# Where VectorE's convolution pieces stand around the weights' low half: reordered pieces, other PSUM banks for the turned results, later outputs

## The chip, the cores and the metric

The kernel runs on one core of a Trainium2 chip. The time is the device time of one execution in microseconds (us); lower is better. The engines are named as in the profile: PE is TensorE (matmuls; PEld its weight loads), DVE is VectorE, ACT is ScalarE, POOL is GpSimd, and SP is the engine that issues most DMAs. Each engine takes its own instructions in the order in which they are written, and they tell each other of finished work by semaphores.

## The reference

One layer of a backbone with three groups of heads over 512 tokens of width 2048, with 256 context tokens ahead of them: a Hyena long convolution of order 2, latent attention and multi-scale pooling, each gated, then the output projection and a norm. What matters here is the big input projection and the two long convolutions:

```
h_l = rmsnorm(x_l, norm_g[l]) * (1.0 + sc) + sh
u_l = h_l @ w_in[l]
...
def hyena_mix(u, lp):
    u = short_conv(u, lp["hy_conv_w"], lp["hy_conv_b"])
    v, x1, x2 = jnp.split(u, 3, axis=-1)
    k_f = hyena_spectrum(L, ...)
    z = x1 * fft_long_conv(v, k_f[:, 0], lp["hy_bias"][0])
    return x2 * fft_long_conv(z, k_f[:, 1], lp["hy_bias"][1])
def fft_long_conv(z, k_f, bias):
    y = irfft(rfft(zf, n=2 * L, axis=1) * k_f, n=2 * L, axis=1)[:, :L]
    return y + zf * bias
```

## The kernel before, in words

All products are made at float32 accuracy from two halves: each operand is cut into a high half (ScalarE copies it to a shorter type) and a low half (VectorE subtracts the high half from the raw value), and three products hi*hi, hi*lo, lo*hi are added up.

The input projection is the main loop. It runs over 68 chunks of weights, n = 0 to 67. A chunk is a tile of 128x1024 that SP loads into `w_raw` (three buffers); ScalarE makes `w_hi` of it (`chunk_high`), VectorE makes `w_lo` (`chunk_low`), and TensorE runs 24 products of 128x512 with it (`half_chunk`, twice 12). In VectorE's program chunk_low(n + 1) stands at the start of turn n of the loop; TensorE's chunk n + 1 waits for it. `w_hi` of chunk n + 1 waits on ScalarE until TensorE is done with chunk n - 1, because there are two buffers of it.

Everything else is written into this loop by hand, by tables of chunk numbers: in turn n each engine gets the pieces whose number comes up. `TF` and `TC` are the turns at which the filter's spectrum and the convolution of order o = 0 and 1 begin: `TC = (9, 25)`, so the first convolution lies in turns 9 to 20 and the second in 25 to 36. A convolution works on two halves of the channels, half 0 and, four turns later, half 1. For each half:
- `turned`: TensorE transposes the signal, ScalarE and VectorE cut it (`zt_hi`, `zt_lo`); `forward` transforms it on TensorE into PSUM banks 2 to 5;
- ScalarE copies half of the result (`odd_parts`, tile `temps`); VectorE makes `quarter_sums`, then `butterflies`, `filtered`, `filtered_sums`, `mirrored` (the product with the filter's spectrum, tiles `temps` and `z_spec`), and `folded`, whose last four operations leave the result in `z_spec`;
- ScalarE makes `g_hi` (`product_high`), VectorE `g_lo` (`product_low`); TensorE's `inverse` multiplies back into banks 6 and 7 (turns TC + 6 and, at the end of the turn, TC + 9), ScalarE copies that to `y_by_time`, and TensorE's `unturned` transposes it one turn later (TC + 7, TC + 10);
- VectorE's `outputs`, two per half, read the transposed result from PSUM, add it to the signal and multiply by the gate.

`neighbour_taps` (VectorE) and `centre` or `last_centre` (ScalarE) are the short convolution of 12 channel tiles; the table `NEIGHBOURS` gives the turn of each. `context_factor`, `context_normed` (VectorE) and `context_shift` (ScalarE) norm three tiles of the context in turns 35 to 37. From turn 39 on, `gate_rows` (VectorE) sums a 16-part product of `w_gate`, whose parts of 1 MB come on the same DMA queue as the chunks' weights.

On VectorE `link` makes an operation signal its end and the next instruction wait for that.

Of the kernel before, what the change touches and what calls it, by code (L numbers as in the profile page):

```python
# [52 lines left out]
NEIGHBOURS = (2, 2, 8, 8, 10, 10, 18, 18, 26, 26, 28, 29)  # L53
# [15 lines left out]
def backbone(nc, mem, t, out):  # L69
# [6 lines left out]
    with ExitStack() as ctx:  # L76
# [526 lines left out]
        def _(eng):  # L603
# [374 lines left out]
            for n in range(4 * B_GROUPS):  # L978
# [34 lines left out]
                if n == TC[1] + 4:  # L1013
                    last_centre()
# [38 lines left out]
                if n == 37:  # L1053
                    for i in range(3):
                        context_shift(i)
# [83 lines left out]
        def _(eng):  # L1139
# [139 lines left out]
            def gate_rows(k):  # L1279

                w = gate_raw[:, (k % 2) * 2048:(k % 2 + 1) * 2048]
                c = silu_c[:, 2 * k:2 * k + 1]
                eng.wait_ge(gate_in[k % 2], 16 * (k // 2) + 16)
                if k == 0:
                    eng.tensor_scalar(gate_acc[:], w, c, None, ALU.mult).then_inc(row_sums, 1)
                else:
                    eng.wait_ge(row_sums, KT + k)
                    eng.scalar_tensor_tensor(out=gate_acc[:], in0=w, scalar=c, in1=gate_acc[:], op0=ALU.mult, op1=ALU.add).then_inc(row_sums, 1)  # L1288
# [120 lines left out]
            def folded(n):  # L1409

                eng.wait_ge(mirror_done, n + 1)
                low_, mirror = backwards(Z, L), backwards(Z, 3 * L)
                eng.tensor_tensor(T[:, 0:2 * L].rearrange("p (x c) -> p x c", x=2), low_, mirror, ALU.add)
                link(eng.tensor_tensor(T[:, 2 * L:4 * L].rearrange("p (x c) -> p x c", x=2), low_, mirror, ALU.subtract))
                for i in range(4):
                    first = quarters(T, 2 * (i // 2) * L, L)
                    second = quarters(T, 3 * L + 256, -L) if i >= 2 else quarters(T, 256, L)
                    eng.tensor_tensor(as2(Z[:, i * L:(i + 1) * L]), first, second, ALU.subtract if i % 2 else ALU.add).then_inc(g_sum, 1)
# [7 lines left out]
            def outputs(o, c):  # L1426
# [6 lines left out]
                y, z = ps[6 + c % 2], u(c)  # L1433
# [173 lines left out]
            for n in range(4 * B_GROUPS):  # L1607
                for o in range(2):
                    if n - TC[o] in (5, 9):
                        product_low(2 * o + (n - TC[o]) // 9)  # L1610
# [28 lines left out]
                for i in range(12):  # L1639
                    if NEIGHBOURS[i] == n and n not in (2, 8):  # L1640
                        neighbour_taps(i)
                for o in range(2):
# [10 lines left out]
                    for half, c in ((0, n - TC[o]), (1, n - TC[o] - 4)):  # L1653
# [3 lines left out]
                        if c == 1:  # L1657
                            quarter_sums(m)
                        if c == 2:
                            butterflies(m)  # L1660
                            filtered(m)
                        if c == 3:
                            filtered_sums(m)
                            mirrored(m)
                        if c == 4:
                            folded(m)
                    if n - TC[o] in UNTURNED:
                        outputs(o, 2 * UNTURNED.index(n - TC[o]))
                        outputs(o, 2 * UNTURNED.index(n - TC[o]) + 1)
                if n == 8:  # L1670
                    neighbour_taps(2)
                    neighbour_taps(3)
                if n == 35:
                    context_factor()
                if n == 36:
                    for i in range(3):
                        context_normed(i)
# [124 lines left out]
        def _(eng):  # L1802
# [146 lines left out]
            def taps(o, l):  # L1949
# [3 lines left out]
                if n:  # L1953
                    eng.wait_ge(taps_mul, n)
                    if l == 0:
                        eng.wait_ge(y_done, 4)
# [9 lines left out]
            def spectrum(o, l):  # L1966
# [4 lines left out]
                if l == 0 and o:  # L1971
                    eng.wait_ge(f_done, 4)
# [64 lines left out]
            def inverse(n):  # L2037
# [4 lines left out]
                if n % 2:  # L2042
                    eng.wait_ge(y_done, 4 * o + 2)
# [17 lines left out]
            def unturned(n):  # L2061

                eng.wait_ge(by_time_done, 2 * n + 2)
                for c in range(2):
                    for times in range(4):
                        a = times % 2 * 256 + c * P
                        mm = eng.transpose(ps[6 + c][:, times * P:(times + 1) * P], by_time[times // 2][:, a:a + P], ident[:])
# [371 lines left out]
```

## Time and profile before

| | |
|---|---|
| median of three runs | 948.12 us (943.9 to 949.07) |
| the profiled execution, its own time | 947.71 us |
| its span, first to last instruction | 945.8 us |
| TensorE busy | 918.8 us, 97% |
| VectorE busy | 636.3 us, 67% |
| ScalarE busy | 399.0 us, 42% |
| mean granted clock of TensorE | 0.997 of full |

The share of busy time is a mean over stages with different limits; which engine is late at a given place is read from the waits and the timeline. An engine's idle time is put down to what ended it. A matmul's row lasts longer than the distance to the next, since matmuls overlap.

### The profile page before, as it was taken

Reading aid. Unit: us, or ns where it says so; the run is one execution under the profiler, and the core shown is the slowest. Engines: PE = TensorE matmul, PEld = TensorE weight load, DVE = VectorE, ACT = ScalarE, POOL = GpSimd, SP = SyncE. Lnnn points to the kernel's source line nnn. Section 1 sums busy time; section 2 is a strip of 40 time slices with the busy share of each in tenths; the row PEclk is TensorE's granted clock in tenths of the full one; section 3 lists DMA queues with packets and bytes.
Section 4 is the critical chain, followed back from the end, with each engine's and each line's share of the span. In section 5 each row is a group of like instructions: output and inputs, shape, how many; then the busy total and the mean of one; then the engine's idle time right before and its main releaser. Section 6 shows DMA issues by size and latency. Waiting matters only on the chain.

```text
span 945.8 us, 12207 instructions
## 1 busy us (share of the span) xinstructions
PE 918.8 (97%) x4866; PEld 761.0 (80%) x4866; DVE 636.3 (67%) x833; ACT 399.0 (42%) x629; POOL 100.0 (11%) x78
## 2 busy tenths in 40 slices
PE   8999999999999999999999999999999999999996
PEld 5677788888778877787778888889898788888885
DVE  5654897789987799855875753877777862414244
ACT  4654666535245352433233433554546451213124
POOL 1222200300003000000005530000000000202020
PEclk9999999999999999999999999999999999999998
DMA  9999933222222212277673251101010145223314
GB/s 368 421 419 415 346 128 101 89 78 101 78 100 89 68 69 88 82 287 258 250 282 113 91 188 56 56 12 56 12 41 16 48 169 230 90 89 111 111 45 178
DMA packets 29685, 137.88 MB, mean 146 GB/s; under 512 B 3739, under 2 KB 4251, under 8 KB 22588
## 3 DMA queue, kind: packets, MB, share of 16 engines
q1 hardware_dynamic: 28864, 136.38, 38.9%
q8 instruction: 39, 0.64, 0.3%
q10 hardware_dynamic: 764, 0.72, 0.3%
q14 instruction: 18, 0.15, 0.0%
HBM read 131.84 MB, written 4.19 MB: 144 GB/s over the span
## 4 chain that ended last, share of the span: by engine, by line
PE 75%; DVE 11%; DMA 7%; issue 3%; ACT 2%; SPq 1%; POOLq 0%; DVEq 0%; ACTq 0%
PE pp L1916 26%; PE pp L2229 18%; PE pp L1946 16%; PE pp L1838 5%; DMA w_raw<-in_wb_dram 4%; DMA ada_raw<-in_w_ada_dram 4%; PE pp L1815 2%; PE pp L2192 2%; PE pp L1846 1%; DVE w_lo L1277 1%; DVE gate_acc L1288 1%; ACT w_hi L720 1%; PE pp L2184 1%; PE pp L2183 1%; DVE softmax_stats L1554 1%
## 5 line engine op out<-in xcount | busy, mean ns | idle before, releaser
L1916 PE MATMUL pp<-h_hi,w_hi 128*128 128x512 f32 x544 | 214.4, 394 | 6.8 <-DVE w_lo L1277 6.7
L1916 PE MATMUL pp<-h_hi,w_lo 128*128 128x512 f32 x544 | 211.9, 390 | 0.0
L1916 PE MATMUL pp<-h_lo,w_hi 128*128 128x512 f32 x544 | 211.9, 389 | 0.0
L1277 DVE TENSOR_TENSOR w_lo<-w_raw,w_hi 128x1024 fp32r<-128x1024 f32 x68 | 88.0, 1294 | 84.4 <-ACT w_hi L720 84.4
L720 ACT ACTIVATE w_hi<-w_raw 128x1024 fp32r<-128x1024 f32 x68 | 71.8, 1056 | 136.5 <-PE pp L1916 88.3
L1916 PEld LDWEIGHTS pp<-h_hi,w_hi 128*128 128x128 f32 x544 | 102.2, 188 | 30.9 <-DVE w_lo L1277 10.2
L1916 PEld LDWEIGHTS pp<-h_hi,w_lo 128*128 128x128 f32 x544 | 102.1, 188 | 21.7
L1916 PEld LDWEIGHTS pp<-h_lo,w_hi 128*128 128x128 f32 x544 | 102.2, 188 | 20.5 <-issue 0.2
L2229 PE MATMUL pp<-wo_hi,m_hi 128*128 128x512 f32 x256 | 100.5, 393 | 0.0
L2229 PE MATMUL pp<-wo_hi,m_lo 128*128 128x512 f32 x256 | 99.6, 389 | 0.0
L2229 PE MATMUL pp<-wo_lo,m_hi 128*128 128x512 f32 x256 | 99.6, 389 | 0.0
L1589 DVE TENSOR_TENSOR wo_lo<-wo_raw,wo_hi 128x2048 fp32r<-128x2048 f32 x16 | 36.7, 2292 | 92.7 <-ACT wo_hi L959 92.7
L959 ACT ACTIVATE wo_hi<-wo_raw 128x2048 fp32r<-128x2048 f32 x16 | 30.6, 1915 | 89.4 <-PE pp L2229 89.4
L2229 PEld LDWEIGHTS pp<-wo_lo,m_hi 128*128 128x128 f32 x256 | 48.1, 188 | 10.5 <-issue 0.5
L2229 PEld LDWEIGHTS pp<-wo_hi,m_hi 128*128 128x128 f32 x256 | 48.1, 188 | 10.2 <-issue 0.5
L2229 PEld LDWEIGHTS pp<-wo_hi,m_lo 128*128 128x128 f32 x256 | 48.0, 188 | 10.1
L595 POOL TENSOR_TENSOR y<-y,gain 128x512 f32<-128x512 f32 x12 | 15.5, 1295 | 337.1 <-ACT out_tmp L966 336.9
L1569 DVE TENSOR_TENSOR pt_lo<-pp,pt_hi 128x768 fp32r<-128x768 f32 x32 | 30.5, 953 | 26.1 <-ACT pt_hi L936 26.0
L936 ACT ACTIVATE pt_hi<-pp 128x768 fp32r<-128x768 f32 x32 | 26.0, 812 | 50.9 <-PE pp L2192 50.9
L928 ACT ACTIVATE U<-pp,softmax_stats 128x768 f32<-128x768 f32 x32 | 28.9, 903 | 27.7 <-DVE softmax_stats L1556 27.6
L553 POOL TENSOR_TENSOR wa_lo<-wa_raw,wa_hi 128x640 fp32r<-128x640 f32 x16 | 27.0, 1689 | 94.2 <-ACT wa_hi L666 94.2
L1155 DVE SCALAR_TENSOR_TENSOR a_lo<-UG,mod,a_hi 128x512 fp32r<-128x512 f32 x16 | 12.0, 749 | 36.6 <-ACT a_hi L615 36.6
(326 smaller groups left out, 1826.5 us busy)
## 6 DMA issues: line engine op xcount, KB each, us to landing
w_raw<-in_wb_dram SPq DMA_DIRECT2D x68, 512.0 KB, 3.3
ada_raw<-in_w_ada_dram SPq DMA_DIRECT2D x15, 2048.0 KB, 12.9
w_gate_raw<-in_w_gate_dram SPq DMA_DIRECT2D x16, 1024.0 KB, 5.5
wo_raw<-in_w_out_dram SPq DMA_DIRECT2D x16, 1024.0 KB, 4.7
wa_raw<-in_wa_dram SPq DMA_DIRECT2D x16, 320.0 KB, 7.5
UG<-in_xT_dram SPq DMA_DIRECT2D x8, 512.0 KB, 9.4
y<-in_x_dram SPq DMA_DIRECT2D x4, 1024.0 KB, 7.8
wh_raw<-in_w_heads_dram SPq DMA_DIRECT2D x4, 768.0 KB, 4.3
```

Of the source, the lines that this page charges most:

```text
L553: eng.tensor_tensor(lane(wa_lo, s, AW, AW), wa_raw(s), lane(wa_hi, s, AW, AW), ALU.subtract).then_inc(wa_lo_done, 1)
L720: eng.activation(lane(wb_hi, n % 2), lane(wb_raw, n % KW), ACT.Copy).then_inc(wb_hi_done, 1)
L928: eng.activation(prob(n % 3).rearrange("p (a b) -> p a b", a=2), psum[:, 2 * (n % 2):2 * (n % 2) + 2, 0:384], ACT.Exp, bias=st[:, 4 * s + ...
L936: eng.activation(pt_hi[:].rearrange("p (k q) -> p k q", k=6)[:, :, o:o + P], psum[:, 4:6, :].rearrange("p a b -> p (a b)")[:, 0:LK].rearra ...
L959: eng.activation(wo_high_[n % 2][:], wo_raw[n % 3][:], ACT.Copy).then_inc(wo_hi, 1)
L1277: eng.tensor_tensor(lane(wb_lo, n % KW), lane(wb_raw, n % KW), lane(wb_hi, n % 2), ALU.subtract).then_inc(wb_lo_done, 1)
L1569: eng.tensor_tensor(lo, psum[:, 4:6, :].rearrange("p a b -> p (a b)")[:, 0:LK].rearrange("p (k q) -> p k q", k=6), hi, ALU.subtract).then_ ...
L1589: eng.tensor_tensor(wo_low_[n % 3][:], wo_raw[n % 3][:], wo_high_[n % 2][:], ALU.subtract).then_inc(wo_lo, 1)
L1838: mm = eng.matmul(ps[i][:], w, x, start=first and n == 0, stop=last and n == 2)
L1916: mm = eng.matmul(ps[i][:], w, x, start=(kk == 0 and m == 0), stop=(kk == KT - 1 and m == 2))
L1946: mm = eng.matmul(dst, w, x, start=first and m == 0, stop=last and m == 2)
L2229: mm = eng.matmul(psum[:, 4 * (b % 2) + tok, :], a, v[:, w:w + L], start=(kk == 0 and m == 0), stop=(kk == 15 and m == 2))
```

## The change

VectorE's pieces of the two convolutions are split up and put at other places around `chunk_low`; the last step of the inverse writes other PSUM banks; the outputs come two turns later; some short pieces go to other turns. On TensorE no instruction moves, only what it waits for. The last four operations of `folded` become a function of their own, `folded_again`.

```diff
-NEIGHBOURS = (2, 2, 8, 8, 10, 10, 18, 18, 26, 26, 28, 29)
+NEIGHBOURS = (2, 2, 8, 8, 10, 10, 18, 19, 26, 26, 30, 34)
...
@@ ScalarE
-                if n == TC[1] + 4:
+                if n == TC[1] + 6:
                     last_centre()
...
-                if n == 37:
-                    for i in range(3):
-                        context_shift(i)
+                if n in (37, 38, 39):
+                    context_shift(n - 37)
...
@@ VectorE
+
+            def folded_again():
                 for i in range(4):
...
-                y, z = ps[6 + c % 2], u(c)
+                y, z = ps[2 + c], u(c)
...
             for n in range(4 * B_GROUPS):
+
                 for o in range(2):
-                    if n - TC[o] in (5, 9):
-                        product_low(2 * o + (n - TC[o]) // 9)
+                    c = n - TC[o]
+                    if c == 5:
+                        quarter_sums(2 * o + 1)
+                    if c in (2, 6):
+                        butterflies(2 * o + c // 4)
+                    if c in (3, 7):
+                        filtered_sums(2 * o + c // 4)
+                    if c in (4, 8):
+                        folded(2 * o + (c - 4) // 4)
+                    if c in (9, 11):
+                        outputs(o, c - 9)
                 if n + 1 < 4 * B_GROUPS:
                     chunk_low(n + 1)
...
-                        if c == 1:
+                        if c == 1 and half == 0:
                             quarter_sums(m)
                         if c == 2:
-                            butterflies(m)
                             filtered(m)
                         if c == 3:
-                            filtered_sums(m)
                             mirrored(m)
                         if c == 4:
-                            folded(m)
-                    if n - TC[o] in UNTURNED:
-                        outputs(o, 2 * UNTURNED.index(n - TC[o]))
-                        outputs(o, 2 * UNTURNED.index(n - TC[o]) + 1)
+                            folded_again()
+                            product_low(m)
+                    if n - TC[o] in (9, 11):
+                        outputs(o, n - TC[o] - 8)
...
-                if n == 36:
-                    for i in range(3):
-                        context_normed(i)
+                if n in (36, 37, 38):
+                    context_normed(n - 36)
...
@@ TensorE
                     if l == 0:
-                        eng.wait_ge(y_done, 4)
+                        eng.wait_ge(by_time_done, 4)
...
                 if l == 0 and o:
-                    eng.wait_ge(f_done, 4)
+                    eng.wait_ge(y_done, 4)
...
                 if n % 2:
-                    eng.wait_ge(y_done, 4 * o + 2)
+                    eng.wait_ge(by_time_done, 2 * n)
...
                 eng.wait_ge(by_time_done, 2 * n + 2)
+                eng.wait_ge(f_done, 4 * (n // 2) + 4)
...
-                        mm = eng.transpose(ps[6 + c][:, times * P:(times + 1) * P], by_time[times // 2][:, a:a + P], ident[:])
+                        mm = eng.transpose(ps[2 + 2 * (n % 2) + c][:, times * P:(times + 1) * P], by_time[times // 2][:, a:a + P], ident[:])
```

How the instructions stand on VectorE is shown at three places. Some lines of the changed kernel have other numbers: `w_lo` is L1277 before and L1276 after, `folded_again` (in `folded` before) L1418 and L1420, `g_lo` L1424 and L1426, the `outputs` L1436 and L1438, then L1438 and L1440.

The first place is half 0 of the first convolution, turns 13 and 14; the first `w_lo` below is that of chunk 15 and the second that of chunk 16. `inv_lo` is a cut of a constant table; L1374 to L1379 are `quarter_sums` of half 1, L1413 and L1414 the first part of `folded`. Before:

```order
L1313 TENSOR_TENSOR inv_lo<-inv_raw,inv_hi 128x512
L1413 TENSOR_TENSOR temps<-z_spec 128x1024
L1414 TENSOR_TENSOR temps<-z_spec 128x1024
L1418 TENSOR_TENSOR z_spec<-temps 128x512 x4
L1424 TENSOR_TENSOR g_lo<-z_spec,g_hi 128x512 x4
L1277 TENSOR_TENSOR w_lo<-w_raw,w_hi 128x1024
L1374 TENSOR_TENSOR z_spec<-pp,temps 128x2x256
L1376 TENSOR_TENSOR z_spec<-pp,temps 128x2x256
L1374 TENSOR_TENSOR z_spec<-pp,temps 128x2x256
L1378 TENSOR_TENSOR z_spec<-temps,pp 128x256
L1379 TENSOR_TENSOR z_spec<-pp,temps 128x256
L1277 TENSOR_TENSOR w_lo<-w_raw,w_hi 128x1024
```

In the changed kernel the first `w_lo` is that of chunk 14 and the last that of chunk 15:

```order
L1413 TENSOR_TENSOR temps<-z_spec 128x1024
L1414 TENSOR_TENSOR temps<-z_spec 128x1024
L1276 TENSOR_TENSOR w_lo<-w_raw,w_hi 128x1024
L1313 TENSOR_TENSOR inv_lo<-inv_raw,inv_hi 128x512
L1420 TENSOR_TENSOR z_spec<-temps 128x512 x4
L1426 TENSOR_TENSOR g_lo<-z_spec,g_hi 128x512 x4
L1374 TENSOR_TENSOR z_spec<-pp,temps 128x2x256
L1376 TENSOR_TENSOR z_spec<-pp,temps 128x2x256
L1374 TENSOR_TENSOR z_spec<-pp,temps 128x2x256
L1378 TENSOR_TENSOR z_spec<-temps,pp 128x256
L1379 TENSOR_TENSOR z_spec<-pp,temps 128x256
L1276 TENSOR_TENSOR w_lo<-w_raw,w_hi 128x1024
```

The first part of `folded` stands ahead of the `w_lo` of chunk 14, and all of `quarter_sums` ahead of that of chunk 15 instead of behind it.

The second place is the end of half 1 of the first convolution, turns 16 to 18: L1406 and L1407 end `mirrored`, the rows on `pp,nrm,U` with the product behind them are an output, and the first `w_lo` below is that of chunk 18. Before:

```order
L1407 TENSOR_TENSOR z_spec<-temps,z_spec 128x512
L1436 SCALAR_TENSOR_TENSOR U<-pp,nrm,U 128x2x128
L1436 SCALAR_TENSOR_TENSOR U<-pp,nrm,U 128x128 x2
L1438 TENSOR_TENSOR U<-U 128x512
L1436 SCALAR_TENSOR_TENSOR U<-pp,nrm,U 128x2x128
L1436 SCALAR_TENSOR_TENSOR U<-pp,nrm,U 128x128 x2
L1438 TENSOR_TENSOR U<-U 128x512
L1277 TENSOR_TENSOR w_lo<-w_raw,w_hi 128x1024
L1413 TENSOR_TENSOR temps<-z_spec 128x1024
L1414 TENSOR_TENSOR temps<-z_spec 128x1024
L1418 TENSOR_TENSOR z_spec<-temps 128x512 x4
L1424 TENSOR_TENSOR g_lo<-z_spec,g_hi 128x512 x4
```

In the changed kernel, from the same row on:

```order
L1407 TENSOR_TENSOR z_spec<-temps,z_spec 128x512
L1413 TENSOR_TENSOR temps<-z_spec 128x1024
L1414 TENSOR_TENSOR temps<-z_spec 128x1024
L1276 TENSOR_TENSOR w_lo<-w_raw,w_hi 128x1024
L1420 TENSOR_TENSOR z_spec<-temps 128x512 x4
L1426 TENSOR_TENSOR g_lo<-z_spec,g_hi 128x512 x4
L1438 SCALAR_TENSOR_TENSOR U<-pp,nrm,U 128x2x128
L1438 SCALAR_TENSOR_TENSOR U<-pp,nrm,U 128x128 x2
L1440 TENSOR_TENSOR U<-U 128x512
L1276 TENSOR_TENSOR w_lo<-w_raw,w_hi 128x1024
```

The two outputs that stood ahead of `w_lo` of chunk 18 stand behind `g_lo`, the second of them behind the `w_lo` of chunk 19; the first part of `folded` stands in their place.

The third place is half 0 of the second convolution, turns 29 and 30; the rows on `U,par` are `neighbour_taps` of tile 11 before and of tile 10 after. Before, from the `w_lo` of chunk 30 to that of chunk 31:

```order
L1277 TENSOR_TENSOR w_lo<-w_raw,w_hi 128x1024
L1302 SCALAR_TENSOR_TENSOR U<-U,par 128x511
L1304 SCALAR_TENSOR_TENSOR U<-U,par 128x511
L1413 TENSOR_TENSOR temps<-z_spec 128x1024
L1414 TENSOR_TENSOR temps<-z_spec 128x1024
L1418 TENSOR_TENSOR z_spec<-temps 128x512 x4
L1424 TENSOR_TENSOR g_lo<-z_spec,g_hi 128x512 x4
L1277 TENSOR_TENSOR w_lo<-w_raw,w_hi 128x1024
```

In the changed kernel, from the `w_lo` of chunk 30 to behind that of chunk 31:

```order
L1276 TENSOR_TENSOR w_lo<-w_raw,w_hi 128x1024
L1420 TENSOR_TENSOR z_spec<-temps 128x512 x4
L1426 TENSOR_TENSOR g_lo<-z_spec,g_hi 128x512 x4
L1374 TENSOR_TENSOR z_spec<-pp,temps 128x2x256
L1376 TENSOR_TENSOR z_spec<-pp,temps 128x2x256
L1374 TENSOR_TENSOR z_spec<-pp,temps 128x2x256
L1378 TENSOR_TENSOR z_spec<-temps,pp 128x256
L1379 TENSOR_TENSOR z_spec<-pp,temps 128x256
L1276 TENSOR_TENSOR w_lo<-w_raw,w_hi 128x1024
L1302 SCALAR_TENSOR_TENSOR U<-U,par 128x511
L1304 SCALAR_TENSOR_TENSOR U<-U,par 128x511
```

As in the first convolution, `quarter_sums` stands ahead of the `w_lo` of chunk 31; the neighbour taps that stood between the `w_lo` of chunk 29 or 30 and the convolution's pieces have left, one pair to behind this `w_lo` and one to turn 34.

## Rows read from the trace of the kernel before

**Rows 1.** The page, part 1: busy us, share of the span, instructions.
```profile
PE 918.8 (97%) x4866; PEld 761.0 (80%) x4866; DVE 636.3 (67%) x833; ACT 399.0 (42%) x629; POOL 100.0 (11%) x78
```

**Rows 2.** Waits: us in total, times, longest.
```profile
DVE w_lo L1277 <- ACT w_hi L720: 84.4, 45, 5.8
...
PE pp L1916 <- DVE w_lo L1277: 6.7, 6, 1.6
```

**Rows 3.** Timeline of PE: start, us, instruction, count, idle before and its releaser.
```profile
254.34 0.39 PE L1916 MATMUL pp<-h_hi,w_lo 128*128 128x512 f32 x1
255.97 0.50 PE L1916 MATMUL pp<-h_hi,w_hi 128*128 128x512 f32 x1 [1.25 <-DVE w_lo L1277]
...
263.19 0.39 PE L1946 MATMUL pp<-g_hi,inv_hi 128*128 128x256 f32 x1 [1.48 <-DVE g_lo L1424]
...
354.70 0.50 PE L1916 MATMUL pp<-h_hi,w_hi 128*128 128x512 f32 x1 [1.24 <-DVE w_lo L1277]
...
376.41 0.50 PE L1916 MATMUL pp<-h_hi,w_hi 128*128 128x512 f32 x1 [1.26 <-DVE w_lo L1277]
...
383.62 0.39 PE L1946 MATMUL pp<-g_hi,inv_hi 128*128 128x256 f32 x1 [1.47 <-DVE g_lo L1424]
```

**Rows 4.** Timeline of DVE, half 0 of the first convolution.
```profile
210.03 1.23 DVE L1277 TENSOR_TENSOR w_lo<-w_raw,w_hi 128x1024 fp32r<-128x1024 f32 x1 [1.76 <-ACT w_hi L720]
...
218.04 1.23 DVE L1277 TENSOR_TENSOR w_lo<-w_raw,w_hi 128x1024 fp32r<-128x1024 f32 x1 [0.80 <-ACT w_hi L720]
219.18 0.69 DVE L1398 TENSOR_TENSOR z_spec<-temps,z_spec 128x512 f32<-128x512 f32 x1
...
220.50 1.22 DVE L1404 TENSOR_TENSOR z_spec<-temps,spectrum 128x1024 f32<-128x1024 f32 x1
...
233.06 1.22 DVE L1277 TENSOR_TENSOR w_lo<-w_raw,w_hi 128x1024 fp32r<-128x1024 f32 x1
...
236.65 1.22 DVE L1277 TENSOR_TENSOR w_lo<-w_raw,w_hi 128x1024 fp32r<-128x1024 f32 x1
```

**Rows 5.** Timeline of ACT around chunks 14 and 15.
```profile
232.26 1.07 ACT L823 ACTIVATE temps<-pp 128x512 f32<-128x512 f32 x2
234.64 1.06 ACT L720 ACTIVATE w_hi<-w_raw 128x1024 fp32r<-128x1024 f32 x1 [1.31 <-PE pp L1916]
```

**Rows 6.** Timeline of PE: the start of chunk 15, and a product in chunk 21.
```profile
234.38 0.45 PE L1916 MATMUL pp<-h_hi,w_hi 128*128 128x512 f32 x1
...
282.51 0.39 PE L1946 MATMUL pp<-tap_hi,fwd_hi 128*128 128x512 f32 x1
```

**Rows 7.** Timeline of DVE, half 1 of the first convolution.
```profile
244.64 1.23 DVE L1277 TENSOR_TENSOR w_lo<-w_raw,w_hi 128x1024 fp32r<-128x1024 f32 x1 [2.10 <-ACT w_hi L720]
...
250.71 1.35 DVE L1436 SCALAR_TENSOR_TENSOR U<-pp,nrm,U 128x256 f32<-128x256 f32 x3
...
254.70 1.22 DVE L1277 TENSOR_TENSOR w_lo<-w_raw,w_hi 128x1024 fp32r<-128x1024 f32 x1
...
258.23 2.50 DVE L1418 TENSOR_TENSOR z_spec<-temps 128x512 f32<-128x512 f32 x4
```

**Rows 8.** Timeline of DVE where the second filter's taps begin.
```profile
274.31 1.23 DVE L1277 TENSOR_TENSOR w_lo<-w_raw,w_hi 128x1024 fp32r<-128x1024 f32 x1
276.36 0.69 DVE L1323 TENSOR_TENSOR temps<-pp,temps 128x512 f32<-128x512 f32 x1 [0.82 <-PE pp L1963]
...
280.17 1.23 DVE L1335 TENSOR_TENSOR tap_lo<-z_spec,tap_hi 128x1024 fp32r<-128x1024 f32 x1 [1.20 <-ACT tap_hi L798]
```

**Rows 9.** Timeline of DVE, half 0 of the second convolution.
```profile
337.25 0.75 DVE L1302 SCALAR_TENSOR_TENSOR U<-U,par 128x511 f32<-128x511 f32 x1
...
338.70 0.68 DVE L1398 TENSOR_TENSOR z_spec<-temps,z_spec 128x512 f32<-128x512 f32 x1
...
353.43 1.22 DVE L1277 TENSOR_TENSOR w_lo<-w_raw,w_hi 128x1024 fp32r<-128x1024 f32 x1
```

**Rows 10.** Waits of SP, the queue of loads; L477 issues `w_gate`.
```profile
SPq L477 <- DVE gate_acc L1288: 62.3, 13, 6.7
```

More of the change, by code:

```diff
@@ L1284, in gate_rows @@
                 if k == 0:
+                    eng.wait_ge(a_scaled, 5)
                     eng.tensor_scalar(gate_acc[:], w, c, None, ALU.mult).then_inc(row_sums, 1)
@@ L1639, in _ @@
                 for i in range(12):
-                    if NEIGHBOURS[i] == n and n not in (2, 8):
+                    if NEIGHBOURS[i] == n and n not in (2, 8, 18, 30, 34):
                         neighbour_taps(i)
@@ L1672, in _ @@
                     neighbour_taps(3)
+                for i in range(12):
+                    if NEIGHBOURS[i] == n and n in (18, 30, 34):
+                        neighbour_taps(i)
                 if n == 35:
                     context_factor()
-                if n == 36:
-                    for i in range(3):
-                        context_normed(i)
+                if n in (36, 37, 38):
+                    context_normed(n - 36)
                 if n in (TC[1] + 12, TC[1] + 13):
```

## The prediction

> **What bounds the kernel now.** I read the page first: TensorE is busy for 918.8 us of a 945.8 us span [rows 1], so nothing but TensorE's idle time, some 27 us, can be won by reordering other engines. Next the table of who waited for whom: VectorE stood idle 84.4 us in front of `w_lo` because ScalarE's `w_hi` was not there [rows 2]. That idle time is free room on VectorE, but only where it lies in the stretch that holds TensorE up. Of TensorE's own waits for `w_lo` there are six, 6.7 us in all [rows 2]. So I went to TensorE's timeline and looked for starts that are further apart than the products need. In the stretch of the two convolutions there are five: before chunk 18 (1.25 us of idle, released by `w_lo`), in front of the inverse products behind chunk 18 (1.48, released by `g_lo`), and the same pair for the second convolution plus one before chunk 31 (1.24, 1.26 and 1.47) [rows 3]. The reader is to see that every one of them is VectorE arriving late, never ScalarE or a transfer.
>
> What one stall is worth is more than its idle column: start to start the first is 255.97 - 254.34 = 1.63, a product normally follows after 0.23 (a chunk is 24 products, some 5.44 us), so 1.40 is lost where the column says 1.25. With that 0.15 added to each, the five are 1.40 + 1.63 + 1.39 + 1.41 + 1.62 = 7.45 us. That is the most that the change can take away here.
>
> **The first half of a convolution, up to `w_lo` of chunk 15.** Before, in VectorE's row, `w_lo`(15) stood at 233.06 and ended at 234.28; TensorE began chunk 15 at 234.38 [rows 4, 6]. So this place was just in time, with 0.1 us to spare. Now I move the row by what is put ahead and behind:
> - `filtered_sums(0)` took 1.32 us (219.18 to 220.50) behind `w_lo`(13). It now stands ahead of it, where VectorE was idle for 0.80 us until ScalarE's `w_hi` came [rows 4]. The room is large enough: `butterflies(0)`, two operations of a `w_lo`'s size (1.14 us start to start) and a wait, 2.4 us, likewise goes ahead of `w_lo`(12), where 1.76 us were idle (210.03). That `w_lo` comes 0.7 later by it, and what lies between it and `w_lo`(13) comes 1.7 earlier: 0.80 + 1.7 of room for 1.32. `w_lo`(13) can't start before `w_hi` is there, so it stays at 218.04, and all behind it is 1.32 us earlier.
> - The first part of `folded` changes places with `w_lo`(14) and `inv_lo`; the sum of the three is the same.
> - New waits on VectorE's own results: `mirror_done` in front of `folded` and `g_lo_done` in front of `quarter_sums(1)` now follow at once on their writers. What such a wait costs I take from the same row: two operations of 512 columns with one wait took 1.32 us (219.18 to 220.50), while four without a wait last 2.50, the last of them 0.69, so that one follows another after (2.50 - 0.69)/3 = 0.60 [rows 4, 7]. 1.32 - 1.20 = 0.12 each, so 0.2 for the two. Bounds: 0 and 0.5.
> - `quarter_sums(1)` now stands ahead of `w_lo`(15). From `w_lo`(15) to `w_lo`(16) it was 236.65 - 233.06 = 3.59 us, less 1.13 for the `w_lo` itself: 2.46 [rows 4].
>
> Sum: 233.06 - 1.32 + 0.2 + 2.46 = 234.40, and its 1.22 us end at 235.62. TensorE asks at 234.38 and so would wait some 1.3 us for a piece that was not late before. This is a new stall, and the one place where the change works against itself. I checked that ScalarE is not later still: `quarter_sums(1)` also needs `temps`, which stood at 232.26 behind `g_hi` and `w_hi`(15) [rows 5]; those follow `folded_again` and come 1.2 us earlier with it. The first of its two copies, 0.6 us long, is done at 231.65, and VectorE gets there at 231.95.
>
> On the price of such a wait the Trainium skill differs: its page "VectorE: DVE Perf Modes", section "The DRAIN you can't avoid", found eight operations as fast with a semaphore after each as with one after the last, so that a wait would cost nothing. The rows here show 0.12 us each [rows 4, 7], so the measurement decides; by the page the new stall would be 1.1 instead of 1.3 us and the time 0.2 us lower.
>
> **The second half, up to the inverse products behind chunk 18.** Before, `w_lo`(17) had 2.10 us of idle time ahead of it (244.64), and four rows later two `outputs` held the engine from 250.71 to 254.70, 3.99 us, just ahead of `w_lo`(18) [rows 7]. After: `filtered_sums(1)` goes into that idle time (1.32 earlier), the two `outputs` leave this place, and the first part of `folded`, 2.39 us (258.23 - 254.70 = 3.53, less 1.14 for the `w_lo`), takes it, with one new wait of 0.1. `w_lo`(18) is 1.32 + 3.99 - 2.5 = 2.8 us earlier against `w_lo`(17), which goes with TensorE's chunk 16. It was 1.4 too late; so it is in time with 1.4 to spare, and the first stall (1.40) is gone. The inverse products need `g_lo`; of what lies between `w_lo`(18) and `g_lo`, 2.39 us have moved ahead, so `g_lo` is 2.8 + 2.4 = 5.2 earlier, against 1.63 + 1.40 needed: that stall is gone too.
>
> First convolution: 1.40 + 1.63 - 1.3 = 1.7 us won.
>
> **Where the outputs go.** They now read banks 2 to 5 and stand around `w_lo`(19) and `w_lo`(21), about 2.0 us each. The first pair meets chunks with room. The second has one piece (2.0) between `w_lo`(21) and the `taps` of the second convolution. Before, `taps` began at 276.36 after 0.82 us of waiting for TensorE; now it begins at 274.31 + 1.14 + 2.0 = 277.45 in the same measure, 1.09 later. `tap_lo` ended at 280.17 + 1.23 = 281.40, and TensorE read it at 282.51 [rows 8, 6]: a spare of 1.11. It is used up to within nothing. I count 0.05 us; bounds 0 and 1. The chunks that follow hold 34 products each for TensorE, 34 x 0.227 = 7.7 us, against 24 and 5.44 otherwise, so VectorE has time there to catch up.
>
> **The second convolution.** The same moves, and two `neighbour_taps` leave chunks 28 and 29 for 30 and 34, each 338.70 - 337.25 = 1.45 us [rows 9]. `w_lo`(31) stood at 353.43. Before `quarter_sums(3)` can begin: 353.43 - 1.32 - 2.90 + 0.2 = 349.41 on VectorE, but `temps` comes from ScalarE: TensorE asked for chunk 31 at 354.70 - 1.39 = 353.31 and so began chunk 30 at 347.87; `w_hi` begins 0.26 after a chunk (234.64 behind 234.38), lasts 1.06, and the first `temps` ends some 0.55 later, 349.7 [rows 3, 5, 6]. So 349.7 + 2.46 = 352.2, and `w_lo`(31) ends at 353.4. The stall of 1.39 shrinks to 0.15. Those before and behind chunk 34 (1.41 and 1.62) go as in the first. Won: 1.39 - 0.15 + 1.41 + 1.62 = 4.3 us.
>
> The context norms spread over chunks 36 to 38, and `last_centre` two chunks later, lie past the last of the five stalls, and the three later waits for `w_lo` (6.7 less 3.75, 2.95 us) belong to the gate stage [rows 2, 3]. I count nothing: the same operations, now a third in each chunk. Were there no room, one norm, 768 columns and so under a `w_lo`'s 1.14 us, would be late at the next `w_lo`.
>
> **Sum.** 7.45 - 1.3 - 0.15 - 0.05 = 5.95. The profiled execution took 947.71 us (945.8 us of span and 1.9 around it), 0.4 under the median shown: **941.7 us**, -0.63%.
>
> **Rivals.**
> - *The gate stage gives it back.* From chunk 41 on, weights arrive behind 1 MB loads of `w_gate`, and TensorE waits three times more [rows 2]. If these were paced by transfers, an earlier arrival would only wait longer: 947.7. Against it: the loads wait for `gate_acc`, 62.3 us in all, not the other way round [rows 10], so they move with the chunks. Chance 0.08.
> - *More is lost on the way.* `w_lo`(31) late as before (1.25 more than I count), and the used-up spare at `tap_lo` costs 0.5 us in three slots: 941.7 + 1.25 + 1.5 = 944.4. For it: three places with no spare left (chunks 15, 21, 31). Chance 0.2.
> - *No new stall at chunk 15,* as its writers come 1.3 us sooner than I think: 940.4. Chance 0.08.
> - *Slower.* VectorE takes its row strictly in order, and `quarter_sums` of the second halves now hold `w_lo`(15) and (31) while they wait for ScalarE, which waits for VectorE's `z_spec`. It ends on the slow side when the two stalls together pass the 7.45 us taken away, and by half a percent at 7.45 + 4.7, 6.1 each: 952.5. Against it: `temps` is 0.3 us ahead of need at the one and 0.3 behind at the other. Chance 0.06, the spread of runs included.
>
> **How the numbers follow.** The forecast has 0.58. Half a percent, 4.7 us, is about what a measurement of this kernel can tell from no change: its three runs lie between 943.9 and 949.07. Faster by more than that are the forecast where its error stays under 1.2 us (0.53 of its 0.58) and the case without a new stall: 0.61. Within: the gate stage, the larger losses and the forecast's upper end: 0.33. Slower: 0.06. The range goes down to the full 7.45 with no new stall and a run's spread below (947.71 - 7.45 = 940.3, less 1.8: 938.5), and up to 947.0, nearly all given back; the likeliest case alone spans 940 to 944.
>
> **What would show it.** In the profile after: no idle in front of chunks 18 and 34 and of both inverse groups; a new wait of 1.0 to 1.6 us in front of chunk 15, released by `w_lo`; 0 to 0.4 in front of chunk 31; products on `tap_hi` in chunk 21 starting within 0.3 us of `tap_lo`'s end; TensorE's three later waits for `w_lo` as before, 2.95 us together. I am wrong if chunk 15 starts on time, if stalls appear in chunks 19 to 24, or if the gate stage's waits grow.

## The result

The changed kernel took **938.03 us** (median of 5 runs, 937.57 to 938.7), the kernel before 945.41 on the same chip (5 runs, 943.47 to 949.07): ratio 0.9917, 95% interval [0.9889, 0.9945], -7.4 us, -0.8%. The forecast was 941.7, and the time lies 0.5 us below the lower end of its range. One run of one experiment (the profiled one of e10) had a mean granted clock of 0.767 and is left out, so no row of e10 is shown.

TensorE is busy as long as before [rows 1], in a span of 936.2 us (the page's first part):

```profile
PE 917.1 (98%) x4866; PEld 761.3 (81%) x4866; DVE 636.2 (68%) x833; ACT 399.4 (43%) x629; POOL 100.6 (11%) x78
```

The waits (us in total, times, longest) answer to [rows 2]:

```profile
DVE w_lo L1276 <- ACT w_hi L720: 75.9, 43, 5.9
...
PE pp L1928 <- DVE w_lo L1276: 1.3, 1, 1.3
```

Six waits of TensorE for `w_lo` have become one. Its timeline at the places of [rows 3, 6], in order: chunk 15, 18, the inverse products behind 18, chunk 21, 31, 34 and the inverse products behind 34.

```profile
234.31 0.39 PE L1928 MATMUL pp<-h_hi,w_lo 128*128 128x512 f32 x1
236.00 0.50 PE L1928 MATMUL pp<-h_hi,w_hi 128*128 128x512 f32 x1 [1.30 <-DVE w_lo L1276]
...
256.04 0.39 PE L1928 MATMUL pp<-h_hi,w_lo 128*128 128x512 f32 x1
256.27 0.39 PE L1928 MATMUL pp<-h_hi,w_hi 128*128 128x512 f32 x1
...
261.48 0.39 PE L1928 MATMUL pp<-h_hi,w_lo 128*128 128x512 f32 x1
261.71 0.28 PE L1958 MATMUL pp<-g_hi,inv_hi 128*128 128x256 f32 x1
...
280.70 0.39 PE L1975 MATMUL pp<-w_lo,filter_hidden 128*128 128x512 f32 x1
280.95 0.50 PE L1958 MATMUL pp<-tap_hi,fwd_hi 128*128 128x512 f32 x1
...
351.67 0.39 PE L1928 MATMUL pp<-h_hi,w_lo 128*128 128x512 f32 x1
352.03 0.50 PE L1928 MATMUL pp<-h_hi,w_hi 128*128 128x512 f32 x1
...
372.05 0.39 PE L1928 MATMUL pp<-h_hi,w_lo 128*128 128x512 f32 x1
372.28 0.39 PE L1928 MATMUL pp<-h_hi,w_hi 128*128 128x512 f32 x1
...
377.49 0.39 PE L1928 MATMUL pp<-h_hi,w_lo 128*128 128x512 f32 x1
377.72 0.28 PE L1958 MATMUL pp<-g_hi,inv_hi 128*128 128x256 f32 x1
```

At 18, 34 and both inverse groups the starts are 0.23 us apart: no wait. At chunk 31 they are 0.36 apart (0.13 lost). At chunk 15 they are 1.69 apart: a new stall of 1.46. VectorE's timeline there shows the forecast order; between the last `g_lo` and `w_lo` stand the five operations of `quarter_sums(1)`:

```profile
229.68 2.48 DVE L1426 TENSOR_TENSOR g_lo<-z_spec,g_hi 128x512 fp32r<-128x512 f32 x4
232.26 0.69 DVE L1374 TENSOR_TENSOR z_spec<-pp,temps 128x512 f32<-128x512 f32 x1
...
234.40 0.42 DVE L1379 TENSOR_TENSOR z_spec<-pp,temps 128x256 f32<-128x256 f32 x1
234.73 1.22 DVE L1276 TENSOR_TENSOR w_lo<-w_raw,w_hi 128x1024 fp32r<-128x1024 f32 x1
```

Where the time went is read from the start of each chunk on TensorE in the two timelines (after minus before, us):

| start of chunk | 14 | 15 | 18 | 19 | 22 | 31 | 34 | 35 | 45 | 46 | 49 | 51 | 53 |
|---|---|---|---|---|---|---|---|---|---|---|---|---|---|
| difference | +0.16 | +1.62 | +0.29 | -1.58 | -1.41 | -2.67 | -4.13 | -6.01 | -6.01 | -6.54 | -8.44 | -9.79 | -9.59 |

The convolutions (chunk 14 to 35) gave 6.01 + 0.16 = 6.17 us; the sum had 5.95. Another 3.6 us came between chunks 45 and 53, where nothing was forecast: the three waits of the gate stage (the chunks during which `w_gate` is loaded), said to stay, are gone, and so the two profiled runs differ by 9.7 us where the medians differ by 7.4. In the kernel before, the three waits stand at chunks 46, 49 and 51 of TensorE's timeline:

```profile
449.25 0.50 PE L1916 MATMUL pp<-h_hi,w_hi 128*128 128x512 f32 x1 [0.37 <-DVE w_lo L1277]
...
467.48 0.50 PE L1916 MATMUL pp<-h_hi,w_hi 128*128 128x512 f32 x1 [1.61 <-DVE w_lo L1277]
...
479.71 0.50 PE L1916 MATMUL pp<-h_hi,w_hi 128*128 128x512 f32 x1 [0.97 <-DVE w_lo L1277]
```

For the first of the three, the view of transfers (count, size, median us from issue to landing) has this for `w_raw` of chunk 46, issued on SP's queue 0.37 us behind 1 MB of `w_gate`, before and then after:

```profile
w_raw<-in_wb_dram SPq DMA_DIRECT2D x1, 512.0 KB, 8.6
```
```profile
w_raw<-in_wb_dram SPq DMA_DIRECT2D x1, 512.0 KB, 6.8
```

Up to that load all issues of the stage follow TensorE's chunks at the same distance in both kernels within 0.6 us, but it landed 1.8 us sooner. Before, `w_hi`(46) could begin only at 446.88, and `w_lo` ended 0.5 us too late:

```profile
446.88 1.06 ACT L720 ACTIVATE w_hi<-w_raw 128x1024 fp32r<-128x1024 f32 x1 [3.65 <-DMA w_raw<-in_wb_dram]
```

So the question for the experiments was whether the change moved these landings (theory B: by the spread norms) or whether they differ from run to run (theory A); and, apart from it, which part of the change earned the 6.17.

### The profile page after: what moved, and what is told of

It reads as the page before. It is cut to its first block, busy times and chain, and to the rows that moved or that the text cites. A ratio compares the mean times of both kernels' runs of the same rounds, so it can differ in the third digit from the quotient of the medians.

```text
span 936.2 us, 12217 instructions
## 1 busy us (share of the span) xinstructions
PE 917.1 (98%) x4866; PEld 761.3 (81%) x4866; DVE 636.2 (68%) x833; ACT 399.4 (43%) x629; POOL 100.6 (11%) x78
## 4 chain that ended last, share of the span: by engine, by line
PE 86%; DVE 6%; DMA 4%; ACT 2%; issue 1%; SPq 1%; POOLq 0%; ACTq 0%; DVEq 0%
PE pp L1928 36%; PE pp L2242 19%; PE pp L1958 16%; PE pp L1850 5%; DMA ada_raw<-in_w_ada_dram 4%; PE pp L1827 2%; PE pp L2205 2%; PE pp L1858 1%; PE pp L2197 1%; PE pp L2196 1%; DVE softmax_stats L1556 1%; DVE w_lo L1276 1%; DVE pt_lo L1571 1%; ACT U L928 1%; PE pp L2027 0%
## 5 line engine op out<-in xcount | busy, mean ns | idle before, releaser
L1276 DVE TENSOR_TENSOR w_lo<-w_raw,w_hi 128x1024 fp32r<-128x1024 f32 x68 | 87.8, 1291 | 76.4 <-ACT w_hi L720 75.9
```

The source lines that it names most:

```text
L1276: eng.tensor_tensor(lane(wb_lo, n % KW), lane(wb_raw, n % KW), lane(wb_hi, n % 2), ALU.subtract).then_inc(wb_lo_done, 1)
```

## Experiments on the gate stage

**e4, the kernel before again, no edit.**

> The kernel before, unchanged, for a second profile of it. Theory A: the five stalls in the convolutions as before, 7.45 us, within 0.1; the three waits of the gate stage differ from the 3.6 us of the first profile by more than 0.5 us in sum, because the landings do. Theory B: the three waits are there at the same chunks (46, 49, 51) and of the same length within 0.3 us.

Measured: 946.25 us median of 12 (943.66 to 949.92), ratio to before 1.0017 [1.0003, 1.0031]. This is the kernel against itself, and 1 lies outside the interval: a difference of this size says nothing here. The profiled run took 944.04 us, 3.7 less than the first profile of the same kernel. TensorE's waits (total, times, longest) hold only the three and two of the convolutions, where [rows 2] had six:

```profile
PE pp L1916 <- DVE w_lo L1277: 3.7, 3, 1.3
...
PE pp L1946 <- DVE g_lo L1424: 2.9, 2, 1.5
```

Its chunks start within 0.29 us of the first profile up to 45 and then run ahead, -3.69 at 53. The three waits do not belong to every run of the kernel. The transfers of the stage (425 to 482 us) in the first profile, and in this one:

```profile
w_gate_raw<-in_w_gate_dram SPq DMA_DIRECT2D x10, 1024.0 KB, 6.7
w_raw<-in_wb_dram SPq DMA_DIRECT2D x9, 512.0 KB, 7.5
```
```profile
w_gate_raw<-in_w_gate_dram SPq DMA_DIRECT2D x10, 1024.0 KB, 4.9
w_raw<-in_wb_dram SPq DMA_DIRECT2D x10, 512.0 KB, 5.7
```

The issues differ too: the chunks' loads were issued 0.4 to 2.6 us behind the starts of chunks 43 to 52 in the first profile, 0.2 to 2.1 us in this one.

**e2, only the norms spread**, in the kernel before:

```diff
-                if n == 36:
-                    for i in range(3):
-                        context_normed(i)
+                if n in (36, 37, 38):
+                    context_normed(n - 36)
```

(and `context_shift` likewise, with its wait).

> The kernel before with nothing but the norms spread over turns 36 to 38 and the shifts over 37 to 39. Theory A: as the kernel before, with the same spread from 943.5 to 949 us. Theory B: without the three waits of the gate stage, 942.0 to 943.9 us in every run, with a spread of 1 us.

Measured: 945.44 us (943.87 to 950.64), ratio 1.0009 [0.9993, 1.0025]. No effect beyond what e4 shows for the same kernel; theory B fails here.

**e1, the opposite edit** in the changed kernel.

> The changed kernel with the three context norms put back into one turn of VectorE (36) and the three shifts into one turn of ScalarE (37), as before the change; all else as changed. Theory A (the waits of TensorE for w_lo in the gate stage come from how fast the loads of w_gate and w_raw happen to land in a run, and the order of VectorE has no part in it): as the changed kernel, 938.0 us, or some tenths up to 3.6 us more in single runs. Theory B (spreading the norms took these waits away): the three waits return, 3.6 us in all, 941.6 us, in every run.

Measured: 939.67 us (937.99 to 942.48, 6 runs), ratio to before 0.9947 [0.9932, 0.9963]; in the profile 2.0 us of waits at chunks 47 and 48, not at 46, 49 and 51. More than the changed kernel, less than B, and not in every run: undecided by itself, so it was taken apart.

**e15, e16, e17**: norms alone in one turn, shifts alone in one turn (both edits as above), and the changed kernel beside them.

> The changed kernel with the three context norms in one turn of VectorE (36), the shifts spread as changed. Theory A: the spread has nothing to do with it, most runs between 937.4 and 938.8 us and some up to 4 us more, as often as in the changed kernel on the same chip (e17). What is left of theory B: runs of 939 us or more in half of the runs or more, as in e1, and none in e17.

> The changed kernel with the three context shifts in one turn of ScalarE (39), the norms spread as changed. Theory A: as e15 and e17. What is left of theory B: late runs here and not in e15 would put it on ScalarE's side, and then w_hi(40) is held by up to 1.5 us and the first load of w_gate that waits for gate_acc with it.

> The changed kernel once more, on the chip of e15 and e16 and beside them, for the share of late runs. Theory A: the same share as in e15 and e16, within what six runs can tell. What is left of theory B: at most one run in six over 938.8 us, against half of them in e15 or e16.

Measured: 940.13 us (938.21 to 941.36), 937.77 (937.62 to 940.96) and 939.51 (937.8 to 942.12), ratios 0.9938 [0.9916, 0.996], 0.992 [0.9895, 0.9945] and 0.9933 [0.991, 0.9957]. Over 938.8 us (late, from here on) were 5, 2 and 4 of 6 runs. The unedited changed kernel has late runs about as often as the edits, and its profile (939.19) has a wait for `w_lo` beside that of chunk 15:

```profile
PE pp L1928 <- DVE w_lo L1276: 2.2, 2, 1.3
```

So theory B fails as it was put on record. Whether norms in one turn make late runs more frequent isn't settled by so few: 9 of 12 runs were late with them (e1, e15), 7 of 23 without (the result, e9, e16, e17).

**e9, the changed kernel again.**

> The changed kernel, unchanged, for more runs of it. Theory A (the landings in the gate stage vary from run to run in either kernel, and the five runs at 937.6 to 938.7 had little of it by luck): runs from 937.6 up, some of them 1 to 4 us higher. Rival (something in the change keeps the gate stage free of waits): every run between 937.5 and 938.8 us.

Measured: 937.88 us (937.42 to 941.45, 6 runs), ratio 0.9929 [0.9908, 0.995]; one run 3 us over the next (941.45 and 938.49), as theory A has it.

**e5 and e14: the chunk's load ahead of the gate's**, in the kernel before and in the changed one:

```diff
-                k = slot - GATES + 2
+                k = slot - GATES + 1
```

> The kernel before with the loads of w_gate one slot later on SP's queue, so that each stands behind the chunk's own w_raw load instead of ahead of it; nothing else. Theory A (a chunk's 512 KB land behind 1 MB of w_gate, and in some runs too late): w_raw of chunks 44 to 52 lands 2 to 4 us sooner after its issue, TensorE waits for no w_lo there, and every run is within 1 us of the fastest runs of before, 943.6 to 944.6 us. Rival (the amount of data in the stage sets the pace, whatever the order): gate_acc then waits for its load and holds w_lo, the waits stay, 945.5 us with runs up to 949.

> The changed kernel as it is, with the loads of w_gate one slot later and nothing else. If the spread of the changed kernel is all from the gate stage: 937.6 us in every run, within 0.5, and 6.1 to 6.2 us under the kernel before with the same loads (943.83 us), which is the change without the gate stage; the prediction said 5.95. Rival (a rest of the gain or of the spread lies elsewhere): a difference under 5.5 or over 6.6 us, or runs above 938.5 us.

Measured: 943.83 us, twelve runs between 943.69 and 944.15 (ratio to before 0.9981 [0.9967, 0.9995]), and 937.47, six between 937.43 and 937.96 (0.992 [0.9903, 0.9936]). The kernel before spread over 7.0 us beside e5 (943.68 to 950.68); both edits spread over 0.5. `w_raw` of the stage now lands 3.3 us after its issue (median of the transfers in e5, and the same in e14):

```profile
w_raw<-in_wb_dram SPq DMA_DIRECT2D x11, 512.0 KB, 3.3
```

The gate loads still come in time; in e5 VectorE waits for one of them once:

```profile
DVE gate_acc L1288 <- DMA w_gate_raw<-in_w_gate_dram: 0.8, 1, 0.8
```

The edit does more than change the order. In the kernel before, SP waits for `gate_acc` before it issues a gate's load, and the chunk's load behind it waits as well; one slot later `gate_acc` is done, and in e5 the chunk's load is issued 0.19 us behind the start of each of the chunks 41 to 53. SP's waits and ScalarE's waits for the chunk between 400 and 490 us, in the first profile and in e5 (L425 issues `w_raw`):

```profile
SPq L477 <- DVE gate_acc L1288: 56.6, 12, 6.7
SPq L425 <- PE pp L1916: 11.1, 4, 4.6
...
ACT w_hi L720 <- DMA w_raw<-in_wb_dram: 41.7, 11, 5.9
```
```profile
SPq L425 <- PE pp L1916: 71.0, 16, 6.0
SPq L477 <- DVE gate_acc L1288: 0.2, 1, 0.2
...
ACT w_hi L720 <- PE pp L1916: 44.0, 12, 4.4
```

ScalarE now waits for TensorE and no longer for a transfer. How much of this comes from the earlier issue and how much from the faster landing isn't shown.

With the gate stage held still, the change is worth 943.83 - 937.47 = 6.36 us (0.67%; on two chips, whose fastest runs of the kernel before were 943.68 and 943.74). The rest of the 7.4 was drawn, not made.

## Experiments on the convolutions

**e3, the piece of chunk 15 put back**: `quarter_sums(1)` behind `w_lo`(15).

```diff
-                    if c == 5:
+                    if c == 5 and o:
                         quarter_sums(2 * o + 1)
...
-                        if c == 1 and half == 0:
+                        if c == 1 and m != 3:
                             quarter_sums(m)
```

> The changed kernel with quarter_sums(1) of the first convolution behind w_lo(15) again (the second convolution as changed). Theory of the prediction (that piece ahead of w_lo(15) is the new stall, 1.46 us, and w_lo(18) has 1.4 us to spare): the stall before chunk 15 goes, none comes at chunk 18, 938.0 - 1.4 = 936.6 us. Rival (the time is only moved: the piece then makes w_lo(16) or the inverse products late): 938.0 us, with a wait of about 1.4 us at chunk 16 to 18.

Measured: 937.39 us (936.32 to 941.39, 6 runs), ratio 0.9933 [0.9915, 0.995]; in the profile no wait at 15 and none at 16 to 18: the convolutions are 7.71 us shorter than before instead of 6.17. The stall was a pure loss. **e6** adds the edit of e5:

> The changed kernel with quarter_sums(1) behind w_lo(15) and the loads of w_gate one slot later. Theory A: 936.3 to 937.3 us in every run, no run above 938. Rival as for the kernel before: 937.4 us with runs up to 941.

Measured: 936.34 us (936.07 to 936.57, 5 runs), ratio 0.9902 [0.9879, 0.9925]: 1.1 under e14.

**e7, all pieces back**, outputs and neighbour taps as changed:

```diff
-                    if c == 5:
-                        quarter_sums(2 * o + 1)
-                    if c in (2, 6):
-                        butterflies(2 * o + c // 4)
-                    if c in (3, 7):
-                        filtered_sums(2 * o + c // 4)
-                    if c in (4, 8):
-                        folded(2 * o + (c - 4) // 4)
+                    if c in (5, 9):
+                        product_low(2 * o + c // 9)
```

(and the calls behind `w_lo` as before.)

> The changed kernel with all ready pieces of the convolution back at their places of before (behind w_lo, product_low ahead of it); outputs in banks 2 to 5 at the later slots, the moved neighbour taps and the spread norms stay. By the sums of the prediction the 3.99 us of outputs that leave the place ahead of w_lo(18) are more than the 1.40 + 1.63 = 3.03 us that it and the inverse products were late, and 2.9 us of neighbour taps are more than the 1.39 at chunk 31: no stall is left in either convolution, 943.7 - 7.4 = 936.3 us in undisturbed runs, 1.4 under the changed kernel. Rival (the pieces ahead of w_lo are needed): stalls of 0.5 us or more come back at chunk 18, behind it, or at 34, 938 us or more.

Measured: 938.15 us (937.1 to 939.07, 6 runs), ratio 0.992 [0.9898, 0.9942]. The median holds gate waits (1.4 us in the profile); the convolutions are 7.59 us shorter than before, with no stall at 15, 18, 31 or 34. VectorE is just in time at chunk 15, as in [rows 4]; the one rest is chunk 21, on TensorE:

```profile
233.14 1.22 DVE L1276 TENSOR_TENSOR w_lo<-w_raw,w_hi 128x1024 fp32r<-128x1024 f32 x1
```
```profile
279.07 0.39 PE L1971 MATMUL pp<-w_lo,filter_hidden 128*128 128x512 f32 x1
279.72 0.50 PE L1954 MATMUL pp<-tap_hi,fwd_hi 128*128 128x512 f32 x1 [0.26 <-DVE tap_lo L1335]
```

The part that gave the change its first words isn't needed for its gain: on top of the outputs it costs 7.59 - 6.17 = 1.4 us.

**e8, only the pieces**, the reverse of e7's diff applied to the kernel before.

> The kernel before with the ready pieces ahead of w_lo as in the change and nothing else (outputs in banks 6 and 7 at their old slots, neighbour taps and norms as before). By the sums of the prediction: a new stall of 1.3 to 1.5 us at chunk 15, 1.3 more at chunk 31 (2.7 in all), and of the 3.03 us at and behind chunk 18 (and 34) 0.4 us won: 943.7 + 1.8 = 945.5 us in undisturbed runs, slower than before. Rival (the pieces are where the gain is): 940 us or less.

Measured: 949.95 us (947.02 to 954.76, 12 runs), ratio 1.0054 [1.0033, 1.0074]: slower. The convolutions are 3.2 us longer where 1.8 was expected. The stalls are the expected ones (1.47 at chunk 15, 2.51 at 18, 2.92 at 31, 2.51 at 34). The missing 1.36 us lies between the starts of chunks 31 and 32, in TensorE's timeline:

```profile
357.44 0.79 PE L1924 MATMUL pp<-h_hi,w_hi 128*128 128x512 f32 x1 [2.76 <-DVE w_lo L1277]
358.03 0.63 PE L1924 MATMUL pp<-h_lo,w_hi 128*128 128x512 f32 x1
358.46 0.63 PE L1924 MATMUL pp<-h_hi,w_lo 128*128 128x512 f32 x1
```

Products follow after 0.43 us instead of 0.23. At chunk 18 the wait was shorter:

```profile
258.88 0.50 PE L1924 MATMUL pp<-h_hi,w_hi 128*128 128x512 f32 x1 [2.35 <-DVE w_lo L1277]
```

The view by windows (busy us and counts of PE, PEld, DVE, ACT, POOL; then PE's granted clock, DMA share and GB/s) shows the clock behind the wait at chunk 31, and then behind that at chunk 18:

```profile
357.40:360.40 3.00, 2.96 (x7) 2.38 (x8) 2.96 (x3) 0.00 (x0) 0.00 (x0) 0.50 0.03 7
...
258.80:261.50 2.70, 2.62 (x11) 2.17 (x12) 2.70 (x6) 2.04 (x4) 0.00 (x0) 1.00 0.08 30
```

**e10, e7 and e5 together.**

> The pieces at their places of before, outputs and neighbour taps as changed, and the loads of w_gate one slot later. By the runs before this one: convolutions 7.5 us shorter than before, no wait in the gate stage: 943.8 - 7.5 = 936.3 us in every run, within 0.5. Rival (the two do not add up): some wait in the gate stage, 937 us or more.

Measured: 936.22 us (936.05 to 936.27 in five runs), ratio 0.9903 [0.9886, 0.992]. The two add up.

**e12, the neighbour taps back** in e10:

```diff
-NEIGHBOURS = (2, 2, 8, 8, 10, 10, 18, 19, 26, 26, 30, 34)
+NEIGHBOURS = (2, 2, 8, 8, 10, 10, 18, 18, 26, 26, 28, 29)
```

(the taps also stand ahead of the convolution's pieces of their turn again, and `last_centre` at its old slot).

> As e10, with the neighbour taps and the last centre at their places of before (18, 28 and 29). By the prediction's step on chunk 31 (1.39 us late, with 2.9 us of neighbour taps leaving the chunks ahead of it): the stall at chunk 31 is back at 1.4 us, the others stay away: 936.3 + 1.4 = 937.7 us. Rival (the outputs' new places alone make room there): no stall, 936.3 us.

Measured: 937.81 us (937.61 to 938.26, 6 runs), ratio 0.9921 [0.9905, 0.9937], as expected; the stall is back where it was, 1.63 between starts:

```profile
350.82 0.39 PE L1921 MATMUL pp<-h_hi,w_lo 128*128 128x512 f32 x1
352.45 0.50 PE L1921 MATMUL pp<-h_hi,w_hi 128*128 128x512 f32 x1 [1.24 <-DVE w_lo L1276]
```

**e11 and e13, the last outputs and the taps**, in e10. e11 calls both outputs where one stood behind `w_lo`(21); the loop visits the first convolution first, so both are ahead of the taps, not behind them as its expectation says. e13 has a loop of its own for the fourth output, behind the taps, and moves TensorE's wait:

```diff
-                if l == 0 and o:
-                    eng.wait_ge(y_done, 4)
+                if l < 2 and o:
+                    eng.wait_ge(y_done, 2 * l + 2)
```

> As e10, with the second pair of outputs behind the taps of the second convolution instead of one of the two ahead of w_lo(21). By the prediction's step on tap_lo (a piece of 2.0 us ahead of taps uses up a spare of 1.11): the 0.42 us that TensorE lost in chunk 21 with the pieces back goes, 0.4 to 0.5 us less than e10: 935.8 us. Rival (the outputs then hold the taps that follow, or the spectrum that waits for y_done): the same as e10 or up to 1 us more, lost in chunks 21 to 24.

> As e10, but the fourth output of the first convolution stands behind the taps of the second (e11 had put it ahead of them, with the third), and TensorE's wait for it moves from the first to the second product group of the filter's spectrum, which is the first to write its bank. If the 2.0 us ahead of taps are the cause of the 0.42 us in chunk 21: no wait for tap_lo there, 936.2 - 0.4 = 935.8 us. Rival (it then holds the next w_lo or taps): as e10 or more, lost in chunks 22 to 24.

Measured: e11 939.69 us (937.88 to 940.83, 6 runs), ratio 0.9937 [0.9919, 0.9955]; e13 **936.04** (935.63 to 936.29, 4 runs), 0.9903 [0.9885, 0.9921]. TensorE's rows in front of `tap_hi` in chunk 21, in e11 and in e13:

```profile
279.12 0.39 PE L1974 MATMUL pp<-w_lo,filter_hidden 128*128 128x512 f32 x1
281.52 0.50 PE L1957 MATMUL pp<-tap_hi,fwd_hi 128*128 128x512 f32 x1 [2.01 <-DVE tap_lo L1335]
```
```profile
278.92 0.39 PE L1974 MATMUL pp<-w_lo,filter_hidden 128*128 128x512 f32 x1
279.15 0.39 PE L1957 MATMUL pp<-tap_hi,fwd_hi 128*128 128x512 f32 x1
```

In the profiled runs, one piece more ahead of the taps costs 2.17 - 0.42 = 1.75 us (0.42 is e7's loss there), and one less takes the 0.42 away; the convolutions of e13 are 8.13 us shorter than before. It is the best version here, by its median 1.4 us under the changed kernel with the same loads (e14); against e10 the runs differ by 0.2 only. Four of e11's runs (939.68 to 940.83) are up to 2.7 us longer than its profiled one. Their mean granted clocks are 0.995 and 0.996, where the profiled run (938.12) and the remaining one (937.88) have 0.998. By estimate, a shortfall of 0.002 to 0.003 over 938 us takes 1.9 to 2.8 us from TensorE, which is the size of the excess. Only the profiled run has a trace, so where the clock fell, and whether the 2.01 us wait brought it about, isn't shown.

## Why the prediction was right, and where it was not

- **The five stalls.** Right: all gone but 0.13 at chunk 31 (forecast 0.15). From the starts they were worth 1.41, 1.87, 1.27, 1.42 and 1.88; the two inverse terms (1.63, 1.62) were too small by 0.25 each: the second product behind a wait also comes some 0.1 us later, at the chunk and at the inverse group, which the sum left out.
- **The new stall at chunk 15.** Right in place and cause (e3); 1.46 where the sum had 1.3. The two waits on VectorE's own results cost some 0.3 us here instead of the 0.2 counted: 0.72 us from start to start in front of `folded` and about 0.78 in front of `quarter_sums`, where 0.60 is usual. The Trainium skill's page "VectorE: DVE Perf Modes", section "The DRAIN you can't avoid", found no extra time for a semaphore after each operation. Had the waits here cost nothing, the sum would have said 1.1, further off.
- **Outputs.** The sum let the moved outputs and the pieces share the credit at chunk 18. e7 and e8 show that outputs and neighbour taps do it alone, and that the pieces alone cost 3.2 us. The row for it was shown: 3.99 us of outputs [rows 7] against 3.03 of stalls.
- **`tap_lo`.** 0.17 in place of 0.05, the spare used up as forecast; e11 and e13 give its price on both sides.
- **Norms and shifts.** Counted as nothing. Right for the chunks in which they stand: from 35 to 45 both profiles are equally long, and e2 shows no effect. Whether they change the share of late runs isn't settled (e1, e15 to e17).
- **The sum and its base: the step that failed.** The sum held that "the three later waits for `w_lo` (6.7 less 3.75, 2.95 us) belong to the gate stage" and would be "as before", and it was made against a profiled execution of 947.71 us. The mechanism of the change was right and nearly its size (5.95 forecast; 6.17 in the profiles, 6.36 between e5 and e14), but that execution held 3.9 us that other runs of the same kernel don't have. From the undisturbed 943.8 the same sum gives 937.9. The range did not make up for it: it allowed 1.8 us of a run's spread below the profiled 947.71, though one of the three runs shown, 943.9, lay 3.8 below it. I had read from [rows 10] that the gate loads wait for `gate_acc` and concluded that no transfer paces the stage. That row says what an issue waits for, and while it waits, the chunk's own load stands unissued behind it on the same queue; whether these 512 KB land in time is in ScalarE's waits for `w_raw` (41.7 us between 400 and 490 us), which I did not weigh.
- **The rival on the gate stage** had the right place and the wrong sign: the stage adds up to 7 us to single runs of the one kernel and 4.7 of the other (52 of 96 runs of the kernel before took over 945 us; the changed kernel was over 938.8 in 5 of 17). The first five runs of the changed kernel had little of it, so the measured 7.4 is 6.4 of change and 1 of draw.

Open: why loads issued alike land at different times. The gate's load issued 4.87 us behind the start of chunk 41 took 7.0 us in the first profile and 5.9 in e4. From there on the issues differ as well, by up to 2.4 us at chunk 46, since a gate's load waits for `gate_acc`, and that for an earlier gate's load. e5 removes what depends on it, not the cause.

## What to carry to other kernels

Before a wait in a profile is put on either side of a sum, see whether the times of its kernel scatter by as much as that wait: three runs from 943.9 to 949.07 said that some us come and go, and one profile shows one draw. A small urgent load belongs ahead of a big patient one on a queue, above all where the big one's issue itself has to wait: one digit in the code took 6.5 us of spread away. And of several moves toward one goal, each is worth a run alone: here two (outputs and neighbour taps) gave the gain, and the third, the pieces ahead of `w_lo`, gave a part of it back.

## What the chip showed that was not expected

A wait of 2.76 us on TensorE (e8, chunk 31) was followed by 3.0 us at a granted clock of 0.50, the 1.2 GHz level, with 0.43 us between products of 512 columns and 1.36 us lost on top of the wait; the wait of 2.35 at chunk 18 of the same run was followed by products at 1.00. So the stall at chunk 31 cost 4.28 us instead of 2.92. All 12 runs of e8 had mean granted clocks of 0.991 to 0.996; apart from e11, the one run of e10 and one run of the kernel before (0.995), every run of the experiments had 0.996 or more. In the gate stage the same 512 KB took 3.3 us from issue to landing when first on the queue, and 5.7 or 7.5 (medians of two runs of one kernel) behind 1 MB.
